# Decode in a hybrid step: key pages loaded in 128-byte runs and turned by VectorE instead of TensorE

**Trace summary.** The page is one execution under the profiler, slowest core; times in us unless marked ns, Lnnn a source line. Parts: engine busy times, 40 slices in busy tenths (PEclk is TensorE's granted clock), DMA queues, the critical chain, the costliest instruction groups (busy, mean ns, idle before and its releaser), DMA issues. The chain is left out here.

```text
span 973.1 us, 13559 instructions
## 1 busy us (share of the span) xinstructions
PE 891.2 (92%) x4925; PEld 560.3 (58%) x4925; DVE 474.7 (49%) x1341; ACT 298.4 (31%) x588; POOL 213.3 (22%) x299
## 2 busy tenths in 40 slices
PE   4999999999999999899889999997599999999785
PEld 4655645555656656556554544543398787878321
DVE  4689889812444344345633343746724233322166
ACT  6750514622334223324422442424000100010222
POOL 3079000012102056771020011241100000000154
PEclk9999999999999999999999999999799999999888
DMA  9550000363994015322741111247799999996393
GB/s 236 145 199 1 2 0 1 103 218 75 413 423 147 3 61 173 136 90 90 303 175 45 44 45 44 83 170 323 246 327 323 295 344 316 364 301 245 117 379 143
DMA packets 72044, 173.87 MB, mean 179 GB/s; under 512 B 17944, under 2 KB 37455, under 8 KB 66471
## 3 DMA queue, kind: packets, MB, share of 16 engines
q1 hardware_dynamic: 62983, 141.31, 43.5%
q0 software_dynamic: 8544, 31.07, 8.8%
q10 hardware_dynamic: 448, 0.59, 0.2%
HBM read 113.76 MB, written 59.24 MB: 178 GB/s over the span
## 5 line engine op out<-in xcount | busy, mean ns | idle before, releaser
L2176 PE MATMUL banks<-arena,mixT 128*128 128x512 f32 x288 | 129.8, 597 | 0.0
L1492 PE MATMUL banks<-xT,arena 128*128 128x384 f32 (+1 forms) x384 | 123.8, 478 | 6.0 <-DVE mx L1703 4.1
L1492 PEld LDWEIGHTS banks<-xT,arena 128*128 128x128 f32 x384 | 71.4, 190 | 56.3 <-DVE mx L1703 11.5
L2176 PEld LDWEIGHTS banks<-arena,mixT 128*128 128x128 f32 x288 | 52.3, 190 | 55.0 <-issue 55.0
L1611 ACT ACTIVATE arena<-arena,mx 128x128 f32<-128x128 f32 (+8 forms) x72 | 58.5, 813 | 76.4 <-DVE mx L1703 75.9
L2338 PE MATMUL banks<-mixT,v_tok 128*128 128x160 f32 x448 | 64.7, 305 | 7.3 <-DVE mixT L2963 7.3
L2338 PEld LDWEIGHTS banks<-mixT,v_tok 128*128 128x128 f32 x448 | 63.7, 195 | 10.4 <-issue 10.4
L2675 POOL DMA_INDIRECT arena<-y_park,slot_s x18 | 17.1, 950 | 231.5 <-DMA y_park<-arena 226.3
L532 PE MATMUL banks<-mixT,xT 128*128 128x512 f32 x144 | 62.7, 594 | 0.0
L2963 DVE STREAM_TRANSPOSE mixT<-arena 128x640 f32<-128x640 f32 x32 | 41.0, 1321 | 43.5 <-DMA arena<-x_slots 43.5
L2338 PEld LDWEIGHTS banks<-mixT,arena 128*128 128x128 f32 x416 | 57.2, 190 | 4.4 <-issue 4.4
(11 more groups left out here) (419 smaller groups left out, 1331.5 us busy)
## 6 DMA issues: line engine op xcount, KB each, us to landing
arena<-in_w_down SPq DMA_DIRECT2D x16, 1024.0 KB, 13.2
arena<-x_slots SPq DMA_DIRECT2D x62, 160.0 KB
x_slots<-xT SPq DMA_DIRECT2D x4, 2048.0 KB, 14.0
y_park<-xT SPq DMA_DIRECT2D x4, 2048.0 KB, 30.3
v_tok<-in_w_up SPq DMA_DIRECT2D x8, 1024.0 KB, 13.7
arena<-in_w_up SPq DMA_DIRECT2D x8, 1024.0 KB, 14.6
y_park<-arena SPq DMA_DIRECT2D x16, 512.0 KB, 11.1
v_tok<-in_w_gate SPq DMA_DIRECT2D x6, 1024.0 KB, 12.0
```

Of the source, the lines that this page charges most:

```text
L1492: last = T.matmul(b[:, 0:cn], w[:, k, :], xT[:, k, c0:c0 + cn], start=(k == 0), stop=(k == KD - 1))
L2176: last = T.matmul(bank[half], mixT[:, k, t * P:(t + 1) * P], w_oh[half][:, k, :], start=(k == 0), stop=(k == KD - 1))
```

**Timings so far.**

- time before, median of 3 runs: 977.06 us (974.56 to 978.22)
- profiled execution: its own time, and its span: 974.91 us, 973.1 us
- TensorE busy: 891.2 us (92%)
- VectorE busy: 474.7 us (49%)
- ScalarE busy: 298.4 us (31%)
- third phase's first TensorE work: 496.38 us from the start of the span

**Reference program.**

```python
k_past = cache_k[page_table, l].reshape(bs, past_len, N_HEADS, HEAD_DIM)   # bs 8, past_len 256, 8 heads x 64
v_past = cache_v[page_table, l].reshape(bs, past_len, N_HEADS, HEAD_DIM)
...
K = jnp.concatenate([k_past.astype(k.dtype), k], axis=1)
s = jnp.einsum('bqhd,bkhd->bhqk', q, K, preferred_element_type=jnp.float32) * SCALE
s = s + cum[:, P:].transpose(0, 2, 1)[..., None] - cum.transpose(0, 2, 1)[:, :, None, :]
pr = jax.nn.softmax(jnp.where(mask, s, NEG_INF), axis=-1)
return jnp.einsum('bhqk,bkhd->bqhd', pr.astype(V.dtype), V)
```

**Patch.** The keys of a page are loaded by four transfers, one for each quarter of the partitions, in runs of 32 numbers (128 B), so that each 32 by 32 block lies where VectorE's block transpose can write it straight to `kT`. TensorE's key transposes and ScalarE's copies of them are gone. VectorE turns pair 0 at the start of the phase, and pairs 1 to 3 late in tiles 2, 4 and 6, after that tile's routing work. The weighing of the values moves from the middle of tiles 1, 3 and 5 to their end, and the turn of those outputs and their copies to the following even tile; pair 3 keeps its old places in tile 7.

```diff
-        kc = arena[...].rearrange("p (b j n) -> p b j n", b=2, j=NPAGE)
+        kc = arena[...].rearrange("p (b j m n) -> p b j m n", b=2, j=NPAGE, n=32)
...
+        def page_blocks(src, q):
+            return src.rearrange("o (i r) (a b n) -> b i (o r a) n", r=4, a=4, b=4)[q]
...
                 def load_keys(d):
-                    sp.wait_ge(s_kt, 4 * d)
                     for i in range(2):
+                        sp.wait_ge(s_kt, 2 * (d - 1) + i + 1)
                         for j in range(NPAGE):
-                            sp.dma_start(kc[:, i, j, :], ck[bass.ds(page(sp, 2 * d + i, j), 1), :, :]
-                                         .rearrange("a p n -> p (a n)")).then_inc(s_k[i], 16)
+                            for q in range(4):
+                                sp.dma_start(kc[32 * q:32 * q + 32, i, j, :, :],
+                                             page_blocks(ck[bass.ds(page(sp, 2 * d + i, j), 1), :, :], q)
+                                             ).then_inc(s_k[i], 16)
...
+                def keys(d, i):                      # VectorE
+                    if d >= 1:
+                        dve.wait_ge(s_k[i], 128 * d)
+                        dve.wait_ge(s_sc, d)
+                    for j in range(NPAGE):
+                        last = V.transpose(kT[:, i, :, j * P:(j + 1) * P].rearrange("p a (n r) -> p r a n", r=4),
+                                           kc[:, i, j, :, :].rearrange("p (r a) n -> p r a n", r=4))
+                    last.then_inc(s_kt, 1)
...
                 for t in range(NT):                  # TensorE
                     d, dec = t // 2, t < BS
-                    if dec and t % 2 == 0:
-                        turn_keys(d, 0)
                     if t >= 1:
                         turn(t - 1)
                     project(t, 0)
+                    if t % 2 == 0 and 1 <= d < 4:
+                        turn_outputs(d - 1)
...
-                    if dec and t % 2 == 0:
-                        turn_keys(d, 1)
                     project(t, 1)
...
-                    if dec and t % 2:
+                    if t == 7:
                         weigh(d)
...
                     project(t, 2)
-                    if dec and t % 2:
+                    if t == 7:
                         turn_outputs(d)
...
                     project(t, 3)
+                    if t % 2 and d < 3:
+                        weigh(d)
...
                     if dec and t % 2 == 0:
                         scores(d)
...
                     elif dec:                        # VectorE, even tiles
                         new_keys(d)
+                        if d >= 1:
+                            outputs(d - 1)
...
                     if t == 8:
                         choose(2)
-                    if dec and t % 2:
+                    if dec and t % 2 == 0:
+                        keys(d, 0)
+                        keys(d, 1)
+                    if t == 7:
                         outputs(d)
                     if t < NT - 1:
                         residual(t)
```

More of the change, by code:

```diff
@@ L1192, in hybrid_step @@
         KC_AT = 2 * TOK
-        kc = arena[:, KC_AT:KC_AT + 2 * NPAGE * DA].rearrange("p (b j n) -> p b j n", b=2, j=NPAGE)
+        kc = arena[:, KC_AT:KC_AT + 2 * NPAGE * DA].rearrange("p (b j m n) -> p b j m n", b=2, j=NPAGE, n=32)
         vc = arena[:, 0:2 * NPAGE * DA].rearrange("p (b j n) -> p b j n", b=2, j=NPAGE)
@@ L1449, in _ @@
                     for j in range(NPAGE):
-                        sp.dma_start(kc[:, i, j, :], ck[bass.ds(page(sp, i, j), 1), :, :]
-                                     .rearrange("a p n -> p (a n)")).then_inc(s_kv, 16)
+                        for q in range(4):
+                            sp.dma_start(kc[32 * q:32 * q + 32, i, j, :, :],
+                                         page_blocks(ck[bass.ds(page(sp, i, j), 1), :, :], q)).then_inc(s_kv, 16)
                         sp.dma_start(vc[:, i, j, :], cv[bass.ds(page(sp, i, j), 1), :, :]
@@ L1460, in _ @@
                 sp.wait_ge(s_lg, 16 * (BS * NPAGE + 1))
-                sp.wait_ge(s_kv, 16 * 4 * NPAGE)
+                sp.wait_ge(s_kv, 16 * 2 * NPAGE * 5)
                 sp.wait_ge(s_xl, 16 * NT)
@@ L1928, in hybrid_step @@
             s_kt = sem("d_keys_turned")
-            s_kc = sem("d_keys_copied")
             s_q = sem("d_new_keys_placed")
@@ L2228, in ranks @@
                     T.matmul(bank[B_SC][:, TOT:TOT + w], all1[0:rows, :], flat, start=True, stop=True).then_inc(s_rk, 1)
[L2230 to L2245, removed]
                 def scores(d):
                     pe.wait_ge(s_q, d + 1)
-                    pe.wait_ge(s_kc, 4 * d + 4)
+                    pe.wait_ge(s_kt, 2 * d + 2)
                     if d == 0:
@@ L2276, in turn_probabilities @@
                     pe.wait_ge(s_ex, d + 1)
+                    if d >= 1:
+                        pe.wait_ge(s_uc, d)
                     for j in range(3):
@@ L2284, in weigh @@
                     pe.wait_ge(s_tc, d + 1)
+                    if d >= 1:
+                        pe.wait_ge(s_wo, d)
                     for j in range(3):
@@ L2493, in take_logits @@
                     S.activation(el[:, t, :], shift_l[:, t, :], ACT.Exp, scale=-1.0).then_inc(s_lc, 1)
[L2495 to L2501, removed]
                 for t in range(NT):
                     d, dec = t // 2, t < BS
-                    if dec and t % 2 == 0:
-                        keys(d, 0)
                     if t >= 1:
@@ L2518, in _ @@
                         take_parts(t - 1)
-                    if dec and t % 2 == 0:
-                        keys(d, 1)
-                    elif dec:
+                    if t >= 1:
+                        take_logits(t - 1)
+                    if dec and t % 2:
                         act.wait_ge(s_pv, d + 1)
@@ L2526, in _ @@
                         S.activation(wo_s, bank[B_OUT][:, :], ACT.Copy, scale=st[:, 2:3]).then_inc(s_wo, 1)
-                    if t >= 1:
-                        take_logits(t - 1)
                 S.activation(ln[2][:, 18:19], ident[:, 0:1], ACT.Sqrt).then_inc(s_tl, 1)
@@ L2742, in new_keys @@
                                   ks_T[:, :, 16 * d:16 * d + 16].rearrange("p a (i n) -> p a i n", i=2)).then_inc(s_q, 1)
+                def keys(d, i):
+                    if d >= 1:
+                        dve.wait_ge(s_k[i], 128 * d)
[4 more added lines that the diff above has]
+                    last.then_inc(s_kt, 1)
                 def maxima(d):
@@ L2868, in overflow_table @@
                     V.tensor_copy(ov_n[:, :], upto_[0:1, E - 1:E]).then_inc(s_tb, 1)
+                keys(0, 0)
+                keys(0, 1)
                 dve.wait_ge(s_zero, 1)
```

**Effect.** The edit cost 0.73% of the run time.

The changed kernel takes 985.34 us (median of 6 runs, 982.94 to 987.14) against 977.70 us of the kernel before in the same runs (974.56 to 980.35): ratio 1.0073, 95% interval 1.0048 to 1.0097. It is slower, where about 1 us less had been forecast. The profiled execution took 983.82 us, its span is 982.1 us.

A forecast was written before the change was run, and what follows sets the result against it. TensorE was taken to bound the stretch from the third phase's start to tile 8; -7.2 + 5 + 1.5 made about -1 us, so 976.5 us was predicted, range 968 to 987.

The forecast's parts named there:

- a saving of 7.2 us on TensorE: Third phase to tile 8: three times 0.95 us (pairs 1 to 3) plus three times 1.47 us (pairs 0 to 2).
- 5 us given back in tile 6: Tile 6: the scores wait about 5 us for VectorE, which turns the keys only after the routing choice.
- 1.5 us at the start of the third phase: Start of third phase: the first pair's sixteen more transfers and their packets delay the residual tiles, counted as 1.5 us.
- one lay in a gap and one, 0.95 us, stood in the open: Each pair's key turns: the first costs nothing while TensorE waits for the residual; the second takes about 0.95 us.
- the weighing would hide 1.47 us of itself in that gap: Odd tiles: the 2.9 us weighing moves into the first key turn's gap and hides 1.47 us, for pairs 0 to 2.
- 13 us in hand: Phase that loads the first pair and residual tiles: it has about 13 us of slack against their delay.
- packets would take some 16 us of the DMA engines: Key loads: a pair's 8192 packets take some 16 us; later pairs have about 40 us for that.
- VectorE has no slack there: Tile 6: scores start at 634.25, VectorE reaches the residual only at 635.32; tiles 2 and 4 have over 6 us slack.
- less 2.5 by which the later weighing was to hold TensorE back: Before tile 6's scores: the later weighing gives TensorE some 2.5 us more work before it gets there.
- Tile 0: counted as nothing: Tile 0: some 1.9 us leave TensorE, but VectorE turns keys ahead of its set-up, for which TensorE soon waits; counted nothing.
- 1.06 had been scaled: VectorE's key turns: a page's transpose takes about 1.06 us, from the 640-number transpose's 1321 ns; a pair takes 4.2 us.
- The strongest rival: Strided transpose writes take twice as long and packets hold up the phase's end: 988 us; only overall slower chance given, 0.30.

**Why the prediction was wrong.**

The forecast was 976.5 us, no real change: a saving of 7.2 us on TensorE, 5 us given back in tile 6, and 1.5 us at the start of the third phase. Measured were 985.3 us, 0.73% (0.48 to 0.97) slower than the kernel before.

**The main cause.** The saving is real, but three waits of TensorE that the change brings or lengthens cost about twice as much. With all three taken away (the first pair's pages in 2 KB runs, the weighing of tile 5 in its old place, the last pair's transposes left out) the kernel took 972.6 us against 979.1 before, ratio 0.9936 (0.9920 to 0.9953). As it leaves the last pair's transposes out, it shows what the waits cost and is no kernel to use. By the traces the start of the third phase lost 5.3 us where 1.5 were forecast, tile 5 lost 1.4 where its like, tiles 1 and 3, gained 2.0 each, and tile 6 lost 7.0 where the forecast comes to 4.6 (5 of waiting less the 0.4 that tiles 2 and 4 gained). These three misses, 3.8, 3.4 and 2.4 us, lead from the forecast's sum of -0.7 us to about the 9.0 by which the traces differ. The largest of them is the load of the first pair's key pages: put alone into the kernel before it made that slower by 0.60% (0.41 to 0.78), 5 to 6 us.

**The saving: right in its mechanism.** The prediction said that of a pair's two key turns one lay in a gap and one, 0.95 us, stood in the open, and that the weighing would hide 1.47 us of itself in that gap. In tiles 1 to 4 TensorE gained 2.0, 0.4, 2.0 and 0.4 us, 4.8 us for two pairs where two thirds of 7.2 are 4.8. (The steps are 2.0 and 0.4 and not 1.47 and 0.95 because the turn of the outputs, some 0.5 us, moved from the odd tile into the even one.) The third pair's share did not show behind the waits of tiles 5 and 6.

**The step that failed most: 1.5 us for the first pair's load.** The prediction reasoned that the phase had 13 us in hand, which is right, that the packets would take some 16 us of the DMA engines, and that the residual tiles would be late by 1.5 us, for which it gave no working; it wrote of sixteen more transfers, where it is sixteen in place of four. It did not price the issuing queue. A quarter page takes a turn of 1.1 us there with 2 KB runs and 1.35 us with 128-byte runs. The start itself is 0.32 and 0.58 us of it; most of the rest is reading the page's number, which the changed kernel does anew for each quarter, some 5.1 us for twelve further reads by an estimate from their lengths (one read per page was not tried). Sixteen starts in place of four pushed the residual tiles, last on that queue, from 465.9 to 484.2 us: 18.25 us, 13 us of slack, 5.3 us of wait. Meanwhile the DMA engines were 0.38 busy, so it was not their speed. With the same sixteen transfers in 2 KB runs the tiles went 4.9 us sooner, counted from the first page, and TensorE's idle time at the start was 2.75 us, 0.2 more than before. So the number of transfers used up the slack, and the short runs made the wait. Loading the tiles ahead of the pages won nothing (986.2 us): then the starts of the pages took longer behind the tiles and the pages ended the phase.

The Trainium skill, on its page "DMA: Bandwidth & Descriptors", section "Issuing engines are not separate DMA queues", says that the time to start a DMA on a sequencer is usually small relative to the DMA itself. Here it was not small: transfers of 64 KB landed 2.5 us after their start while starts came 1.35 us apart, 0.58 us of it the start itself, and the issuing queue, not the engines, set the pace.

**A wait that was not seen: tile 5.** The prediction counted the weighing's 1.47 us for tile 5 as for the others. But in tile 5 TensorE next needs VectorE's routing choice, for the rank sums, and in the kernel before it got there at 612.30, just after VectorE finished (612.01). With the weighing and the turn of its outputs moved behind, it arrived over 3 us early and waited 3.2 us. With the weighing put back, that wait was gone and tile 5 took 21.35 us from turn to turn instead of 22.84, about the 21.42 of before. In three other kernels with the same wait it took 24.5 to 26.0 us, with a lower granted clock after the wait (0.50 to 0.77, here 1.00), so the changed kernel's trace shows this cost at its lowest. The work ahead of a wait had been hiding it.

**Tile 6: foreseen, and then undersized.** The prediction said that VectorE has no slack there, that the keys stand behind the routing choice, and that the scores would wait about 5 us. They waited 5.29: 1.36 for the choice, 3.8 for the four transposes; with these left out, but for two small ones, they waited 1.79. That 5 came out is in part luck, for the terms it gave (VectorE 1.07 behind, transposes 4.2, output copies 0.9, less 2.5 by which the later weighing was to hold TensorE back) add up to 3.7. The 2.5 did not come: TensorE reached the scores 16.3 us after the turn of tile 5, 16.6 before, and VectorE's list, which waits on that turn through ScalarE, ended the choice 17.6 us after it in both kernels. There the copies' 0.87 us were made up by one operation that took 0.51 us instead of 1.42; why stays open. Not counted was what follows a wait: the scores up to the next turn took 4.89 us instead of 2.82, with the granted clock at 0.50 in the window after the wait, the lower of the two levels (the last row below). Tile 6 cost 7.0 us in all.

**Tile 0: counted as nothing, rightly, but for another reason.** The prediction thought that VectorE's set-up would be late for TensorE. It was not, but only because TensorE was slow itself: its two key turns were gone (1.8 us), and its first sixteen projections took 8.9 us, up to the start of the next operation, instead of 6.9. In 6.9 us it would have come to the set-up's results at 508.6, and these were ready at 509.2, so some 0.6 us of waiting would have been left, by this estimate. These are windows of the changed kernel, from the idle stretch, from the projections after it and from tile 6's scores (clock, DMA share and GB/s are the last three):

```profile
496.00:499.00 3.00, 0.00 (x0) 0.00 (x0) 0.00 (x0) 0.00 (x0) 0.00 (x0) 0.50 0.60 240
...
502.00:505.00 3.00, 3.00 (x4) 1.15 (x4) 3.00 (x4) 0.00 (x0) 2.92 (x7) 0.50 0.70 205
...
641.00:644.00 3.00, 2.65 (x12) 1.64 (x14) 1.30 (x2) 0.00 (x0) 0.00 (x0) 0.50 0.82 324
```

The granted clock is 0.50, 1.2 of 2.4 GHz, while TensorE idles and for some microseconds after. In the kernel before it read 1.00 from 493 to 511 us.

**The transpose: right.** VectorE's 128 by 512 block transpose with strided writes took 1.08 us; 1.06 had been scaled from one of 128 by 640 that took 1.32. The strongest rival had it take twice that, which fell, and the load hold up the phase's end, which came true through the issuing queue. No pair's turn waited for its pages.

**What to carry to other kernels.**

When one transfer becomes four, price the issuing queue first: starts times their spacing, what is done between two starts, and what stands last on that queue; the packets and the bandwidth come after. Work moved out of the way of a busy engine goes into another engine's list at a definite place, so look at each tile by itself, above all at the one where that list is already late. And before a piece of work is moved ahead or behind, look at what the engine waits for next: the piece may be hiding a wait that its move lays open.

**What the runs showed of the hardware.**

A start on the issuing queue grew with the number of runs: 0.34 us in the median for the transfer of a whole page in 128 runs of 2 KB, 0.32 us for a quarter page in 32 runs of 2 KB, 0.58 us for a quarter page in 512 runs of 128 B. Behind 4.7 MB of transfers under way one start took 4.05 us.

After the changed kernel's waits of 7.8 and 5.3 us TensorE ran at half clock (granted clock 0.50), at a price of 2.0 us in tile 0 and 2.1 us in tile 6. It did not follow the length of the wait alone: after the 3.2 us in tile 5 the next eight projections took 3.65 us in the changed kernel and 6.40 in the one without the last transposes, while at the start of the third phase 2.75 us of idle time, with the first pair's pages in 2 KB runs, were followed by half clock (sixteen projections in 9.78 us). What decides between these stays open.
